# The state-space mixer with its input scaling, rotation table and diagonal moved off VectorE, and TensorE multiplying the identity before the outputs

## The diff under test

The gain of the norm no longer multiplies `uc`: it is multiplied into B (`b_raw`) on VectorE, from a PSUM tile that one matmul of the gain rows with a 0/1 matrix (`pick`) fills, and GpSimd multiplies it into the skip `d`. The scaling of the input rows by `rstd` (nine instructions) goes from VectorE to ScalarE, where the 64 copies to `uc` become 16 plain ones of four groups each. The four instructions of the rotation table go to ScalarE, ahead of its 23rd chunk-state copy; the diagonal `dd` goes to GpSimd. B is loaded between the fourth and the fifth row block of x instead of behind the eighth. The eight-row stores of `h_dram` are issued by ScalarE instead of SyncE. From the fifth carry on (`b == 5`), TensorE multiplies the identity by itself 30 times into an unused PSUM place, ahead of its wait for the outputs. Declarations of semaphores and of `gq` are cut from the diff.

```diff
@@ -137,7 +137,7 @@
         gd = s1[0:G, 6 * JC:6 * JC + 2 * C].rearrange("p (x c) -> p x c", x=2)
-        gw = s1[0:G, 6 * JC + 2 * C:6 * JC + 2 * C + P]
+        g_raw = s1[0:2, 7 * JC:8 * JC]
         ldt = s1[0:J, 7 * JC - 2:7 * JC]
@@ -176,6 +175,7 @@
         zm = sb("zm", [P, 2, G])
+        pick = zm[0:2, :, :].rearrange("p n g -> p (n g)")
         zmt = sb("zmt", [P, C, L])
@@ -229,13 +230,16 @@
                 sp.dma_start(gd[:, x, :], src.rearrange("(g c) -> g c", c=C)).then_inc(gd_in, 16)
+            sp.dma_start(g_raw.rearrange("r (j c) -> r j c", c=C), t["norm_mix"][0].rearrange("(j r c) -> r j c", r=2, c=C)
+                         ).then_inc(g_in, 16)
             sp.dma_start(xm, t["meta_tokens"]).then_inc(xm_in, 16)
...
                 sp.dma_start(xs[:, q, :], t["x"][0].rearrange("(n s) d -> s n d", s=L)[L - 1 - q]).then_inc(x_in[q], 16)
-            for x, src in enumerate((t["ssm_b_re"][0], t["ssm_b_im"][0])):
-                for r in range(2):
-                    sp.dma_start(b_raw[r * S:(r + 1) * S, x],
-                                 src.rearrange("(j r) p c -> r p j c", r=2)[r]).then_inc(b_in, 16)
+                if q == 3:
+                    for x, src in enumerate((t["ssm_b_re"][0], t["ssm_b_im"][0])):
+                        for r in range(2):
+                            sp.dma_start(b_raw[r * S:(r + 1) * S, x],
+                                         src.rearrange("(j r) p c -> r p j c", r=2)[r]).then_inc(b_in, 16)
             for x, src in enumerate((t["ssm_c_re"][0], t["ssm_c_im"][0])):
@@ -247,16 +251,12 @@
-            for q in range(NH):
-                sp.wait_ge(h_copied, q + 1)
-                sp.dma_start(h_dram[:, h_groups(q), :], hbuf[:, q % HB]).then_inc(h_out[q % HB], 16)
-                if q % (NH // 2) == NH // 2 - 1:
-                    f = q // (NH // 2)
-                    gs = slice(f * G // 2, (f + 1) * G // 2)
-                    for b in range(HB):
-                        sp.wait_ge(h_out[b], 16 * (f + 1) * NH // (2 * HB))
-                    for k in range(L):
-                        sp.dma_start(tm[k * C:(k + 1) * C, gs, 0:P], h_dram[:, gs, k * C:k * C + P]).then_inc(tm_in, 16)
+            for f in range(2):
+                gs = slice(f * G // 2, (f + 1) * G // 2)
+                for b in range(HB):
+                    sp.wait_ge(h_out[b], 16 * (f + 1) * NH // (2 * HB))
+                for k in range(L):
+                    sp.dma_start(tm[k * C:(k + 1) * C, gs, 0:P], h_dram[:, gs, k * C:k * C + P]).then_inc(tm_in, 16)
@@ -291,9 +291,15 @@
             make_identity(nc, pool, ident, ident_step)
+            nc.gpsimd.memset(pick, 1.0).then_inc(pick_set, 1)
+            pool.wait_ge(pick_set, 1)
+            nc.gpsimd.affine_select(out=pick, in_=pick, compare_op=ALU.is_ge, fill=0.0, base=0, pattern=[[1, P]],
+                                    channel_multiplier=-S).then_inc(pick_set, 1)
+            pool.wait_ge(pick_set, 2)
+            nc.gpsimd.affine_select(out=pick, in_=pick, compare_op=ALU.is_ge, fill=0.0, base=S - 1, pattern=[[-1, P]],
+                                    channel_multiplier=S).then_inc(pick_set, 1)
             pool.wait_ge(gd_in, 32)
-            nc.gpsimd.tensor_copy(gw.rearrange("p (q c) -> p q c", c=C),
-                                  gd[:, 0, :].unsqueeze(1).to_broadcast([G, L, C])).then_inc(gw_set, 1)
+            nc.gpsimd.tensor_tensor(gd[:, 1, :], gd[:, 1, :], gd[:, 0, :], ALU.mult).then_inc(gw_set, 1)
             pool.wait_ge(consts_set, 2)
@@ -305,15 +311,25 @@
+            pool.wait_ge(bbar_done, 1)
+            pool.wait_ge(gd_copied, 1)
+            nc.gpsimd.affine_select(out=dd, in_=dcol[:, :].unsqueeze(2).to_broadcast([C, G, C]), compare_op=ALU.is_equal,
+                                    fill=0.0, base=0, pattern=[[0, G], [1, C]], channel_multiplier=-1).then_inc(dd_done, 1)
+
             pool.wait_ge(xm_t, 1)
...
+            def norm_inputs(first):
+                act.wait_ge(rstd_done, 2 + first // 4)
+                for q in range(first, first + 4):
+                    nc.scalar.mul(xt[:, :, q, :], xs[:, q, :].rearrange("p (g c) -> p g c", c=C), rstd[:, q:q + 1]
+                                  ).then_inc(xn_done, 1)
+
             act.wait_ge(gd_t, 1)
-            nc.scalar.copy(gq[:], psr[:, 1, 0:G]).then_inc(gd_copied, 1)
-            nc.scalar.copy(dcol[:], psr[0:C, 1, G:2 * G]).then_inc(gd_copied, 1)
+            nc.scalar.copy(dcol[:], psr[0:C, 1, 0:G]).then_inc(gd_copied, 1)
             act.wait_ge(xm_in, 16)
@@ -323,23 +339,29 @@
                                          bias=halfpi[:, :]).then_inc(trig_done, 1)
+                    act.wait_ge(rstd_done, 1)
+                    nc.scalar.mul(xm, xm, rstd[0:N_META, XT:NT]).then_inc(xn_done, 1)
+                    norm_inputs(0)
                 act.wait_ge(x_in[q], 16)
...
             act.wait_ge(squares_done, NT)
+            norm_inputs(4)
             for k in range(G // 4):
                 act.wait_ge(xt_done, k + 1)
-                for gi in range(4):
-                    g = 4 * k + gi
-                    last = nc.scalar.mul(uc[:, g, 2:NCH], uc_bank(k)[:, gi * P:(gi + 1) * P], gq[:, g:g + 1])
-                last.then_inc(uc_done, 1)
+                nc.scalar.copy(uc[:, 4 * k:4 * k + 4, 2:NCH], uc_bank(k).rearrange("p (g n) -> p g n", g=4)).then_inc(uc_done, 1)
                 if k == 9:
...
             for j in range(J + 1):
+                if j == 22:
+                    act.wait_ge(pb_done, 1)
+                    for o, a, src, sign in ((0, 0, pb_r, 1.0), (0, 1, pb_i, -1.0), (1, 0, pb_i, 1.0), (1, 1, pb_r, 1.0)):
+                        nc.scalar.mul(rot[:, o].rearrange("p (e q j) k -> p q e j k", q=2, j=4)[:, a],
+                                      src.rearrange("p k (e j) -> p e j k", j=4), sign).then_inc(rot_set, 1)
                 if j < J:
@@ -359,6 +381,8 @@
                                psr[0:C, q % 4, :].rearrange("p (g m) -> p g m", g=4)).then_inc(h_copied, 1)
+                act.wait_ge(h_copied, q + 1)
+                nc.scalar.dma_start(h_dram[:, h_groups(q), :], hbuf[:, q % HB]).then_inc(h_out[q % HB], 16)
@@ -500,14 +524,12 @@
-            dve.wait_ge(rstd_done, 1)
-            V.tensor_scalar(xm, xm, rstd[0:N_META, XT:NT], None, ALU.mult).then_inc(xn_done, 1)
-            for q in range(L):
-                dve.wait_ge(rstd_done, 2 + q // 4)
-                V.tensor_scalar(xt[:, :, q, :], xs[:, q, :].rearrange("p (g c) -> p g c", c=C), rstd[:, q:q + 1], None,
-                                ALU.mult).then_inc(xn_done, 1)
+            dve.wait_ge(squares_done, 1)
             dve.wait_ge(b_in, 16 * 4)
             qr, qi = (x.unsqueeze(2).to_broadcast([P, J, C]) for x in (R[14], R[15]))
+            dve.wait_ge(g_mm, 1)
+            link(V.tensor_tensor(b_raw, b_raw, psr[:, 3, :].rearrange("p (j c) -> p j c", c=C).unsqueeze(1).to_broadcast([P, 2, J, C]),
+                                 ALU.mult))
             b_re, b_im = b_raw[:, 0], b_raw[:, 1]
@@ -541,27 +563,19 @@
                     dve.wait_ge(squares_done, NT)
-                    V.tensor_tensor(uc[:, :, 0:2], psr[:, 0, 0:2 * G].rearrange("p (g n) -> p g n", n=2),
-                                    gq[:, :].unsqueeze(2).to_broadcast([P, G, 2]), ALU.mult).then_inc(ucm_done, 1)
+                    V.tensor_copy(uc[:, :, 0:2], psr[:, 0, 0:2 * G].rearrange("p (g n) -> p g n", n=2)).then_inc(ucm_done, 1)
...
                      pb_r[:, m - 1], pb_i[:, m - 1], n)
-            for o, a, src, sign in ((0, 0, pb_r, 1.0), (0, 1, pb_i, -1.0), (1, 0, pb_i, 1.0), (1, 1, pb_r, 1.0)):
-                last = V.tensor_scalar(rot[:, o].rearrange("p (e q j) k -> p q e j k", q=2, j=4)[:, a],
-                                       src.rearrange("p k (e j) -> p e j k", j=4), sign, None, ALU.mult)
-            link(last)
-
-            dve.wait_ge(ident_step, 2)
-            dve.wait_ge(gd_copied, 2)
-            V.tensor_tensor(dd, ident[0:C, 0:C].unsqueeze(1).to_broadcast([C, G, C]),
-                            dcol[:, :].unsqueeze(2).to_broadcast([C, G, C]), ALU.mult).then_inc(dd_done, 1)
+            V.memset(ptiny[:], 0.0).then_inc(pb_done, 1)
             dve.wait_ge(c_copied, 2)
...
             dve.wait_ge(st_in, J)
+            dve.wait_ge(rot_set, 4)
             M1 = 4 * NBLK
@@ -575,6 +589,8 @@
             for b in range(1, NBLK - 1):
+                if b == 5:
+                    V.memset(ptiny[:], 0.0).then_inc(carries_begun, 1)
                 link(V.tensor_tensor(prc, rot[:, :, :, BLK - 1], carry[:, :, b].unsqueeze(1).to_broadcast([P, 2, 2 * J]),
@@ -655,8 +671,10 @@
             pe.wait_ge(gw_set, 1)
-            T.transpose(psr[:, 1, 0:G], gw, ident[0:G, 0:G])
-            T.transpose(psr[0:C, 1, G:2 * G], gd[:, 1, :], ident[0:G, 0:G]).then_inc(gd_t, 1)
+            T.transpose(psr[0:C, 1, 0:G], gd[:, 1, :], ident[0:G, 0:G]).then_inc(gd_t, 1)
+            pe.wait_ge(g_in, 16)
+            pe.wait_ge(pick_set, 3)
```

(9 more changed lines are left out.)

## The program it belongs to

```python
def rmsnorm(x, g):
    xf = x.astype(F32)
    y = xf * lax.rsqrt(jnp.mean(xf * xf, axis=-1, keepdims=True) + RMS_EPS)
    return (y * g.astype(F32)).astype(x.dtype)

def s5_mixer(u, a_re, a_im, log_dt, b_re, b_im, c_re, c_im, d_skip, w_glu):
    ...
    lam = lax.complex(a_re.astype(F32), a_im.astype(F32))
    dt = jnp.exp(log_dt.astype(F32))[:, None]
    a_bar = jnp.exp(lam * dt)
    b = lax.complex(b_re.astype(F32), b_im.astype(F32))
    b_bar = ((a_bar - 1.0) / lam)[:, :, None] * b
    bu = jnp.einsum('blgc,gpc->blgp', ug, b_bar)
    ...
    _, states = lax.associative_scan(combine, (a_seq, bu), axis=1)
    c = lax.complex(c_re.astype(F32), c_im.astype(F32))
    y = jnp.einsum('blgp,gcp->blgc', states, c).real.reshape(bsz, L, D_MODEL)
    z = jax.nn.gelu(y + d_skip.astype(F32) * uf).astype(u.dtype)
    val, gate = jnp.split(z @ w_glu, 2, axis=-1)
    return val * jax.nn.sigmoid(gate)
...
    for layer in range(DEPTH):
        if layer < N_A_LAYERS:
            h = h + s5_mixer(rmsnorm(h, norm_mix[layer]), ...)
        else:
            ...
        h = h + hier_moe(rmsnorm(h, norm_ffn[layer]), ...)
```

## The kernel as it stood

| us from the start | PE | DVE | ACT | granted TensorE clock | DMA share |
|---|---|---|---|---|---|
| 20 to 40 | 12.30 | 19.59 | 8.35 | 0.99 | 0.28 |
| 40 to 60 | 14.11 | 19.35 | 13.73 | 0.75 | 0.00 |
| 60 to 80 | 20.00 | 19.42 | 14.98 | 1.00 | 0.00 |
| 80 to 100 | 19.42 | 19.55 | 10.10 | 1.00 | 0.26 |
| 100 to 120 | 2.81 | 19.38 | 0.97 | 0.62 | 1.14 |
| 120 to 140 | 0.00 | 18.96 | 1.03 | 0.50 | 1.05 |
| 140 to 160 | 11.05 | 18.24 | 5.91 | 0.69 | 0.18 |
| 160 to 180 | 19.71 | 15.81 | 10.75 | 1.00 | 0.20 |

### Profiler output for the unedited kernel

The page is one execution under the profiler, slowest core; times in us unless marked ns, Lnnn a source line. Parts: engine busy times, 40 slices in busy tenths (PEclk is TensorE's granted clock), DMA queues, the critical chain, the costliest instruction groups (busy, mean ns, idle before and its releaser), DMA issues. The chain is left out here.

```text
span 2271.2 us, 31409 instructions
## 1 busy us (share of the span) xinstructions
PE 1989.0 (88%) x10653; PEld 1575.6 (69%) x10653; DVE 1615.0 (71%) x1646; ACT 1247.6 (55%) x1493; POOL 369.7 (16%) x679
## 2 busy tenths in 40 slices
PE   4839999759999999998289899998499999999991
PEld 3538777548888888887177656666378888888881
DVE  8986321558888888886632277763588888888885
ACT  5424110437777777776210155554277777777772
POOL 1000000301221121111211010112122122112214
PEclk9969999869999999999589969999799999999995
DMA  3354200639999999995421010003389999999985
GB/s 97 41 52 153 84 1 1 245 101 363 378 375 371 366 369 375 374 379 229 180 57 47 29 66 1 1 1 138 131 328 350 363 376 380 380 382 389 382 321 232
DMA packets 134793, 504.64 MB, mean 222 GB/s; under 512 B 38256, under 2 KB 68272, under 8 KB 83504
## 3 DMA queue, kind: packets, MB, share of 16 engines
q1 hardware_dynamic: 116288, 469.81, 57.1%
q0 software_dynamic: 18432, 33.86, 3.9%
HBM read 488.47 MB, written 47.32 MB: 236 GB/s over the span
## 5 line engine op out<-in xcount | busy, mean ns | idle before, releaser
L1384 DVE TENSOR_TENSOR moe_lo<-moe_raw,moe_hi 128x2048 fp32r<-128x2048 f32 x378 | 860.8, 2291 | 122.0 <-ACT moe_hi L1169 121.0
L1169 ACT CAST moe_hi<-moe_raw 128x2048 fp32r<-128x2048 f32 x374 | 714.5, 1914 | 156.3 <-PE moe_ps_g L1524 77.5
L1522 PE MATMUL moe_ps_g<-moe_hi,moe_x_hi 128*128 128x512 f32 x512 | 212.8, 416 | 7.8 <-DVE moe_x_lo L1389 4.7
L1522 PE MATMUL moe_ps_y<-moe_hi,moe_h_hi 128*128 128x512 f32 x512 | 209.2, 409 | 3.7 <-DVE moe_h_lo L1400 3.7
L1523 PE MATMUL moe_ps_g<-moe_hi,moe_x_lo 128*128 128x512 f32 x512 | 206.9, 404 | 0.0
L1524 PE MATMUL moe_ps_g<-moe_lo,moe_x_hi 128*128 128x512 f32 x512 | 206.5, 403 | 0.0
L1523 PE MATMUL moe_ps_y<-moe_hi,moe_h_lo 128*128 128x512 f32 x512 | 204.3, 399 | 0.0
L1524 PE MATMUL moe_ps_y<-moe_lo,moe_h_hi 128*128 128x512 f32 x512 | 204.0, 398 | 0.0
L1524 PE MATMUL moe_ps_u<-moe_lo,moe_x_hi 128*128 128x512 f32 x512 | 203.0, 396 | 0.0
L1522 PE MATMUL moe_ps_u<-moe_hi,moe_x_hi 128*128 128x512 f32 x512 | 202.8, 396 | 0.0
L1523 PE MATMUL moe_ps_u<-moe_hi,moe_x_lo 128*128 128x512 f32 x512 | 202.8, 396 | 0.0
(11 more groups left out here) (392 smaller groups left out, 3729.5 us busy)
## 6 DMA issues: line engine op xcount, KB each, us to landing
moe_raw<-moe_w_gate SPq DMA_DIRECT2D x128, 1024.0 KB, 6.9
moe_raw<-moe_w_up SPq DMA_DIRECT2D x128, 1024.0 KB, 7.9
moe_raw<-moe_w_down SPq DMA_DIRECT2D x128, 1024.0 KB, 7.3
moe_raw<-y_dram SPq DMA_DIRECT2D x16, 1024.0 KB, 11.6
mix_r<-ssm_w_glu SPq DMA_DIRECT2D x16, 512.0 KB, 6.0
xn_dram<-moe_work SPq DMA_DIRECT2D x16, 512.0 KB, 6.7
mix_r<-x SPq DMA_DIRECT2D x8, 512.0 KB, 7.3
mix_r<-h_dram SPq DMA_DIRECT2D x16, 256.0 KB, 11.6
```

The costliest lines, as they stand in the source:

```text
L1169: A.copy(hi[:, slot(number, k), :], raw[:, k, :]).then_inc(hi_done, 1)
L1384: V.tensor_tensor(lo[:, slot, :], raw[:, k, :], hi[:, slot, :].bitcast(F32), ALU.subtract).then_inc(lo_done, 1)
L1522: T.matmul(out, x_h, w_h, start=first, stop=False)
```

## Forecast, written ahead of the run

VectorE was taken to set the pace up to the first correction, with the tm loads the next limit. Outputs 7 us earlier plus 0.5 us of warm start: 2271.8 - 7.5 = 2264.3 us, range 2260.8 to 2267.8.

## On the chip

New time over old: 0.9954, so close to no change.

The kernel took 2262.66 us as a median of 6 runs (2260.66 to 2263.33), against 2271.98 us before (6 runs): a ratio of 0.9954, with a 95% interval of 0.9944 to 0.9963, about 9.3 us less. The profiled execution took 2260.66 us and has a span of 2258.9 us, 12.3 us less than the profile before; it is the fastest of the six, so the two profiles differ by 3 us more than the medians.

What follows compares the result with a forecast made beforehand.

Steps and rivals of the forecast that it cites:

- VectorE has 7.95 us less to do ahead of the scan, so the outputs could start at 141.0 us.: VectorE's table work ahead of the scan: row scaling, rotation table and diagonal leave, a gain product comes; scan 7.95 us earlier.
- the 1.21 us credited for the diagonal: VectorE ahead of the scan: taking the diagonal from it was to save 1.21 us.
- The loads of `tm`, issued until 130.2 us, land 11.6 us later, near 142 us, and set the start of the outputs.: Next limit before TensorE's outputs: DMA loads of tm land near 142 us, so outputs start about then, a gain of 7 us.
- stores by ScalarE would close some gaps: DMA queue during the loads of tm: stores issued by ScalarE close some gaps but do not shorten transfers; no size given.
- A warm start is worth at most 1.6 us, 0.5 us counted.: First outputs on TensorE: 30 products save at most half of some 3.3 us; 0.5 us counted, as the clock may fall again.
- The later half of x and the rotation table cost the chunk states only slack, of 11 us.: Chunk states before the scan: x reaches TensorE a few us later, ScalarE gives some 2 us; most of 11 us slack stays.
- The gain reaches the end.: Behind the start of the outputs TensorE is busy throughout, so the 7.5 us gain carries to the kernel's end.

## Review

### Why the forecast of 2264.3 us held, and which of its steps did not

The main cause of the 9.3 us: VectorE, which had paced the mixer up to its outputs, lost the scaling of the input rows, and TensorE's outputs started 5.8 us earlier (143.16 us against 148.95 us) at full clock. With the row scaling put back on VectorE, and B loaded behind all of x again, the outputs started at 148.72 us and the ratio to the kernel before went from 0.9954 to 0.9988; the last load of `tm` landed at 147.47 us there, so the two held up that path as well. The lead counts only with two other parts of the change. Without the 30 products of the identity the outputs ran 11.33 us at half clock and the mixer ended 5.1 us later, so that of 7.3 us in the mixer 2.2 us was left. With the stores issued by SyncE again, the table `tm` landed at 147.70 us instead of 141.22 us (4.5 us of it by the stores, 2 us by later chunk states), and the time was that of the kernel before (ratio 0.9997). The sum of the forecast came near by luck: several of its terms missed, in both directions.

- *VectorE has 7.95 us less to do ahead of the scan, so the outputs could start at 141.0 us.* Right in kind, too large: the scan came 5.84 us earlier. The removed and added pieces were priced well (the gain product took 1.22 us against 1.21 us forecast). Two pieces were left out: the powers ended at 22.15 us instead of 21.56 us, since the sines on ScalarE came later behind x (15.02 us instead of 14.44 us), and one product of 128x896 elements took 2.37 us instead of 1.08 us beside GpSimd's 2.42 us for the diagonal. So the 1.21 us credited for the diagonal were never gained: with the diagonal back on VectorE that product took 1.08 us and the scan did not start later. The Trainium skill, SBUF — State Buffer, section "SBUF: two separate sides", says that VectorE and GpSimd hold their shared pair of ports for a whole instruction, and that a VectorE operation with two SBUF inputs can so be blocked by a GpSimd operation that reads SBUF; the trace agrees, the product ending 0.92 us after GpSimd's instruction did.
- *The loads of `tm`, issued until 130.2 us, land 11.6 us later, near 142 us, and set the start of the outputs.* The time came out (141.22 us), but by luck, and the limit was wrong: the first correction ended 1.8 us later, at 143.0 us, and VectorE kept the pace. The 11.6 us is the median of 16 loads; the last one took 14.4 us before and landed at 144.56 us. After the change the last load was issued at 126.7 us and took 14.5 us. So the forecast start of 142 us, only 1.2 us off the measured 143.16 us, comes from misses against each other. What was underrated is the queue: that stores by ScalarE would close some gaps measured 4.5 us from the last chunk state to the landing, without which there is no gain.
- *A warm start is worth at most 1.6 us, 0.5 us counted.* This is the step that failed most. Against the old kernel the full clock gave 1.5 us (first output to last addition took 256.8 us before, 255.2 us after), but the bound took the old cold time (3.45 us by the trace) as fixed. With the products left out of the changed kernel it was 11.33 us, and the mixer ended 5.1 us later. The products also last 8.30 us and end 0.94 us before the outputs, not 4 us.
- *The later half of x and the rotation table cost the chunk states only slack, of 11 us.* Right for the scan: the states ended at 85.61 us against 84.75 us, ahead of it. But the slack was counted to the scan alone. TensorE forms the in-chunk response behind the states, so the loads of `tm` follow them too, and those landed 1.8 us ahead of the first correction. In the single execution with the diagonal back on VectorE the states ended 2.4 us later, and the outputs waited 2.16 us for `tm`. The table took ScalarE 3.40 us, not 2, and TensorE stood 2.71 us waiting for ScalarE's copy behind it; from 75.32 us its clock was at half for 3.4 us:

```profile
75.19 1.07 PE L719 MATMUL mix_psr<-mix_r,mix_s 128*64 128x130 f32 x8 [2.71 <-ACT mix_s L369]
```

- *The gain reaches the end.* Right, and more: 7.3 us come from the mixer, and the median fell by 9.3 us. In the profiles 1.6 us of the rest lie in the router, where the clock fell earlier and off the path. The kernel before with the products alone gains 1.7 us there too; the kernels with the row scaling or the stores put back do not. Some 3 us more of the profiles' 12.3 us lie behind it, where two stretches at half clock were shorter or missing; the profile after is the fastest of its six executions, and the two medians differ by 3 us less. The forecast of the sum, 7.5 us, fits the mixer's 7.3 us by errors that cancel. How much of the last 2 us is owed to the change in every run stays open.

### What to carry to other kernels

When an engine that paces a stage is relieved, list what the next engine waits for at the new start (data, transfers, its clock) and price each at the new moment: here the relief of VectorE was worth 2.2 us of mixer without the warm start, and without the moved stores the median gained nothing. Count slack to every consumer, not only to the nearest: the chunk states had time to spare for the scan, but little for `tm`. Take the length of a cold start from a run, not from the old kernel, and let the filler work end just ahead of the real work. Before work is moved to GpSimd, look at which VectorE operations run beside it.

### What the runs showed of the hardware

The time that TensorE needed to get back to full clock was far from constant. From the start of continuous issue it took 3.45 us with the outputs of the kernel before, 11.33 us with the same outputs of the changed kernel without its products, and 9.53 us where the outputs started 5.5 us behind the products. With the products of the identity it took 2.8 to 5.5 us in five runs (133.92 to 136.76 us and 139.51 to 144.97 us are the ends). Each microsecond of the outputs at half clock cost about 0.45 us: the stretch from first output to last addition grew from 255.2 us to 260.3 us with 11.33 us of it, and to 259.5 us with 9.53 us. The clock was kept over an idle time of 0.94 us and of 2.16 us between the products and the outputs; over 5.54 us it was lost, 4.8 us after the last product (142.20 to 147.03 us). What decides between 3.45 and 11.33 us was not isolated.
